# A two-layer diffusion trunk on 8 cores: x's second half, pooling's groups and two sets of constants change their places in the queues

## The chip, the cores and the metric

The kernel runs on the 8 cores of one Trainium2 chip, one program for all of them. The cores don't exchange anything: cores 0 to 3 compute four context sequences of 256 tokens each, cores 4 to 7 one sample of 1024 tokens each. So every core has 1024 tokens. The metric is device time in microseconds of the slowest core, as the median of several runs; less is better.

## The reference, cut to what matters

```python
def _layer(x, mod, s0, rotate, ...):                       # DEPTH = 2 layers, D_MODEL = 1024
    sh1, sc1, ga1, sh2, sc2, ga2 = jnp.split(mod, 6, axis=-1)   # mod = silu(c) @ w_ada + b_ada
    h = _rms_norm(x, g_norm1) * (1.0 + sc1) + sh1
    proj = h @ w_in                                        # 11 groups of 256 columns
    a, uv, p, r = jnp.split(proj, [2 * GROUP_W, 4 * GROUP_W, 5 * GROUP_W], axis=-1)
    ya = _conformer_conv(a, ...)
    yb = _chunk_gmlp(uv, gmlp_ws, gmlp_b)                  # u * (ws @ v + b)
    yc = _multiscale_pool(p, pool_w, pool_scale)
    yd, s_new = _retention(r, ...)                         # queries and keys of 2 directions, with rope
    x = x + ga1 * (jnp.concatenate([ya, yb, yc, yd], axis=-1) @ w_out)
    h = _rms_norm(x, g_norm2) * (1.0 + sc2) + sh2
    gt, up = jnp.split(h @ w_ffn_in, 2, axis=-1)
    return x + ga2 * ((jax.nn.silu(gt) * up) @ w_ffn_out), s_new
```

What the change touches is the head of a layer: the norm and modulation of x that give h, the keys' and queries' projections with rope, the projection p of the pooling branch, and the constants of the gate (ws and b).

## The kernel before, in words

Everything lies transposed, features on the 128 partitions and tokens along a row. x is xT, eight tiles (kt 0 to 7) of 128 features by 1024 tokens in f32; the tokens are worked on in two halves of 512. h is hT in bf16.

**Order.** Each engine has its own program, written out by hand, and runs it strictly in that order; semaphores join them. Matmul results go to PSUM through small rings of tiles: `big` has three, `duo` and `turn` two, `solo` one. A ring's tile is taken again when its reader has copied it out. Two engines issue transfers: POOL issues the weights, chunk by chunk in the order of `_chunk_order` (w_ada, w_rk, w_rq, pool, vv, two w_ada, and so on), each as soon as PE has read what lay in its slot, and casts f32 to bf16 on the way; SP issues x, small f32 tables and the outputs.

**The head of layer 0.** Four chunks of w_ada are multiplied with silu(c) (`pe_mod`) and finished on DVE (`dve_mod_fin`, signal `mod_done`), in the order `FIRST_MODS`, 2, 3, 0, 1. The norm of a half is: ScalarE squares (`act_sq`, L831), DVE adds in pairs (`dve_pairs`, L1139), PE sums over features (`pe_stats`, L472), ScalarE takes the root (`act_rs`, L840 and L843), DVE scales (`dve_scale`, L1149) and ScalarE shifts into hT (`act_shift`, L851). For the second half of tokens POOL does five of the eight scales (`SCALE_POOL`, L1491).

**The 16 units** (`UNITS`, `pe_heads`). A unit u is one head's keys or queries for one half of tokens: u0 to u3 the keys (w_rk, four heads that land one by one), u4 to u7 the queries (w_rq), both on tokens 0 to 511; u8 to u15 the same on tokens 512 to 1023. A unit is eight matmuls (`pe_project`, L483), two multiplies on DVE (L1187, L1188), one rope matmul (L489), which PE issues behind the next unit's projection, and a copy on ScalarE (L879). In between stand the stats of the second half (behind the unit `STATS_AT`, 4 in layer 0 and 1 in layer 1), its squares on ScalarE in layer 0 (behind the copies of u1 and u2), its pair sums on DVE (behind u2 and u3), its scales (`SCALE_DVE`) and its shifts (`SHIFT_AT`), in layer 0 at u5 to u7, in layer 1 at u3 to u6.

**Behind the units.** `pe_pool_proj` has four groups of eight matmuls (two column tiles by two halves, L483 too), copied out on ScalarE (L893). Then come the values (`pe_values`, L536) with four key transposes among them, the conv branch, attention, the gates (`pe_gate`, L713), the output projection and the feed-forward.

**Constants.** `spbf` holds in front conv_pw, wsT and pool_bd (640 KB in bf16), and behind them the identity and the rope permutation. `sp32` holds small vectors, then gb_tab (the gate's bias), then the decay and edge tables.

SP's order at the start is the small vectors, the rope factors, x's first half in two transfers, and then:

```python
            e.wait_ge(*w_here(('ada', 0, FIRST_MODS[3])))
            for k in range(2):
                e.dma_start(out=xT[:, 1, 4 * k:4 * k + 4, :], ...).then_inc(x_in[1][k].mark(), 16)
            e.wait_ge(head_in[1][3].sem, head_in[1][3].at(0))
            e.dma_start(out=sp[:, small_cols:NS], in_=d_sp[:, small_cols:NS]).then_inc(tab_in.mark(), 16)
```

Of the kernel before, what the change touches and what calls it, by code (L numbers as in the profile page):

```python
# [25 lines left out]
STATS_AT = (4, 1)  # L26
SCALE_DVE = ({5: 1, 6: 4, 7: 7}, {3: 1, 4: 4, 5: 7})
SCALE_POOL = (0, 2, 3, 5, 6)
SHIFT_AT = ({5: (0, 1, 2), 6: (3, 4, 5), 7: (6, 7)}, {3: (0, 1), 4: (2, 3), 5: (4, 5), 6: (6, 7)})
# [207 lines left out]
def _emit(counts, final):  # L237
# [13 lines left out]
    with contextlib.ExitStack() as st:  # L251
# [120 lines left out]
        tab_in = Sig(prog, "tab_in", 16)  # L372
        sb_in = Sig(prog, "sb_in", 16)
# [118 lines left out]
        def pe_heads(e, l):  # L492

            for u, (s, h, half) in enumerate(UNITS):
                name = ('rk', l) if s == 0 else ('rq', l)
                if half == 0:
                    e.wait_ge(head_in[s][h].sem, head_in[s][h].at(l))
                wv = wview(name)
                pe_project(e, lambda kt: wv[:, h, kt, :], l, 0, half, 'qk', l, s, h, half, fine=(s == 0 and h == 0), ring=qk_ring[u])
                if u == 0:  # L500
                    e.wait_ge(rope_in.sem, rope_in.at())
                if u > 0:
                    pe_rope(e, l, u - 1)
                if u == STATS_AT[l]:
                    pe_stats(e, l, 0, 1)
                if u == 14:
                    pe_mod(e, l, 4 + 3 * l)

        def pe_pool_proj(e, l):

            wv = wview(('pool', l))
            e.wait_ge(*w_here(('pool', l)))
            for ti in range(2):
                for half in range(2):
                    pe_project(e, lambda kt: wv[:, kt, ti * 128:(ti + 1) * 128], l, 0, half, 'p', l, ti, half)
                    if (ti, half) == (0, 0):
                        pe_rope(e, l, 15)
            pe_mod(e, l, 5 + 3 * l)

        def pe_key_transpose(e, l, h):  # L520
            if h == 0:
                e.wait_ge(*qk_copied(l, 15))
                e.wait_ge(sb_in.sem, sb_in.at())
            pT = turn.take(e, 'tp', l, h).bitcast(BF16)
            for c in range(8):
                cs = slice(c * 128, (c + 1) * 128)
                ins = e.transpose(out=pT[:, cs], in_=QK[:, 0, h, cs], identity=ident)
            ins.then_inc(turn.full.mark('tp', l, h), 1)
# [179 lines left out]
        def pe_gate(e, l, ti, half):  # L708
            pst = duo.take(e, 'gate', l, ti, half)
            for c4 in range(4):  # L710
                for hl in range(2):
                    h = 2 * ti + hl
                    ins = e.matmul(pst[hl * 64:(hl + 1) * 64, c4 * 128:(c4 + 1) * 128], lhsT=vv[:, half * 4 + c4, h * 64:(h + 1) * 64],  # L713
                                   rhs=wsT[:, l, h, :], start=True, stop=True, tile_position=(0, hl * 64))
            ins.then_inc(duo.full.mark('gate', l, ti, half), 1)
# [82 lines left out]
        def tensor(e):  # L798
# [5 lines left out]
            for l in range(DEPTH):  # L804
                pe_heads(e, l)
                pe_pool_proj(e, l)
# [65 lines left out]
        def act_heads(e, l):  # L872
            for u, (s, h, half) in enumerate(UNITS):
                if u == STATS_AT[l]:
                    act_rs(e, l, 0, 1)
                for kt in SHIFT_AT[l].get(u, ()):
# [4 lines left out]
                if l == 0 and u in (1, 2):  # L881
                    for kt in range(4 * u - 4, 4 * u):
# [4 lines left out]
        def act_pool_values(e, l):  # L887
            if l == 0:
                e.wait_ge(pad_zero.sem, pad_zero.at('p'))
            for ti in range(2):  # L890
                for half in range(2):
                    e.wait_ge(big.full.sem, big.full.at('p', l, ti, half))
                    e.activation(out=pp[:, ti, 2 * half:2 * half + 2, 8:264],  # L893
                                 in_=big.of('p', l, ti, half)[:].rearrange("p (s x) -> p s x", s=2), func=AF.Copy).then_inc(
                        big.by_act.mark('p', l, ti, half), 1)
# [181 lines left out]
        def scalar(e):  # L1077
# [13 lines left out]
            for l in range(DEPTH):  # L1091
                act_heads(e, l)
                act_pool_values(e, l)
# [86 lines left out]
        def dve_heads(e, l):  # L1180
            e.wait_ge(rope_tab.sem, rope_tab.at(l))
            for u, (s, h, half) in enumerate(UNITS):
# [6 lines left out]
                if l == 0 and u in (2, 3):  # L1189
                    dve_pairs(e, 0, 0, 1, 4 * u - 8, 4 * u - 6)  # L1190
                if u in SCALE_DVE[l]:
                    dve_scale(e, l, 0, 1, SCALE_DVE[l][u])
# [107 lines left out]
        def dve_gate(e, l, ti, half):  # L1300
            e.wait_ge(duo.full.sem, duo.full.at('gate', l, ti, half))
            e.tensor_tensor(out=s_gmlp[:, ti, HS[half]].rearrange("p (c i) -> p c i", c=4),
# [228 lines left out]
        def gpsimd(e):  # L1531
# [3 lines left out]
            for i in range(len(chunks)):  # L1535
# [3 lines left out]
                elif chunks[i] == ('rq', 0):  # L1539
# [8 lines left out]
        def sync(e):  # L1548
            small_cols = SP32_OFF['gb_tab'][0]
            e.dma_start(out=sp[:, 0:small_cols], in_=d_sp[:, 0:small_cols]).then_inc(sp_in.mark(), 16)  # L1550
# [3 lines left out]
            e.wait_ge(*w_here(('ada', 0, FIRST_MODS[3])))  # L1554
# [3 lines left out]
            e.dma_start(out=sp[:, small_cols:NS], in_=d_sp[:, small_cols:NS]).then_inc(tab_in.mark(), 16)  # L1558
            for l in range(DEPTH):
# [5 lines left out]
                for i in (1, 3, 5, 7):  # L1565
                    e.wait_ge(*step_done(l, i))
                e.dma_start(out=d_st[l].rearrange("p (a b) -> p a b", a=4), in_=kept).then_inc(st_out.mark(l), 16)
# [196 lines left out]
```

## Time and profile before

| | |
|---|---|
| median of 3 runs | 821.45 us (820.53 to 823.97) |
| the profiled execution | 823.34 us |
| its span on the slowest core (core 6) | 820.1 us |
| spans of the eight cores | 818.3 to 820.1 us |
| mean granted TensorE clock of the cores | 0.982 to 0.996 |
| PE, matmuls | 751.6 us, 92% of the span |
| DVE | 390.7 us, 48% |
| ScalarE (ACT) | 313.2 us, 38% |
| POOL | 128.7 us, 16% |

The span goes from the first to the last instruction of a core; the 3.2 us between it and the execution's time lie around it. A busy share is that of the whole span, and PE's 92% is spread unevenly: it is nearly idle in the first 40 us. In a timeline a line is a run of like instructions: its start, its length, the engine, the source line, what is written from what, and in brackets the idle time ahead of it with what ended that. L numbers are lines of the kernel before.

### The profile page before, as it was taken

The numbers are of one execution on the slowest core, as the hardware profiler recorded it, in microseconds if no ns is written. First come the engines' busy times: TensorE is split into PE (matmuls) and PEld (weight loads), VectorE is DVE, ScalarE is ACT, GpSimd is POOL, SyncE is SP. The second block draws the span as 40 slices with busy tenths as digits, with TensorE's granted clock in tenths as the row PEclk, the third lists the DMA queues.
The fourth block names the chain that finished last, engine by engine and source line by source line (L and its number), as shares of the span: only waits on it lengthen the run. The fifth ranks groups of instructions, "written<-read, shape, count | busy, mean of one in ns | idle before, by whom it ended". The sixth has DMA issues, their size and how long they took to land.

```text
span 820.1 us, 13422 instructions; the slowest of 8 cores (818.3 to 820.1 us)
## 1 busy us (share of the span) xinstructions
PE 751.6 (92%) x4722; PEld 349.6 (43%) x4800; DVE 390.7 (48%) x637; ACT 313.2 (38%) x531; POOL 128.7 (16%) x162
## 2 busy tenths in 40 slices
PE   0378999999999999999999999999999999999994
PEld 0133445444444444444444454544444444444441
DVE  3346465767554646521337465767653222211244
ACT  2255454968611111131225336787921111111211
POOL 1214431201010101011124070300100000001100
PEclk9999999999999999999999999999999999999997
DMA  9999991797999999469999983492984646259994
GB/s 180 165 215 181 164 168 48 109 165 129 143 144 151 152 154 153 71 79 154 152 143 140 157 143 75 56 152 45 148 132 62 95 61 88 36 74 145 154 177 149
DMA packets 33310, 104.73 MB, mean 128 GB/s; under 512 B 2272, under 2 KB 3040, under 8 KB 32736
## 3 DMA queue, kind: packets, MB, share of 16 engines
q0 software_dynamic: 28928, 92.22, 75.8%
q1 hardware_dynamic: 4320, 11.67, 4.7%
q8 instruction: 41, 0.67, 0.3%
q14 instruction: 21, 0.17, 0.1%
HBM read 190.84 MB, written 5.24 MB: 239 GB/s over the span
## 4 chain that ended last, share of the span: by engine, by line
PE 80%; DMA 6%; DVE 5%; issue 5%; ACT 4%; DVEq 0%; POOL 0%; ACTq 0%; POOLq 0%
PE ps L483 47%; PE ps L792 18%; PE ps L761 4%; PE ps L536 3%; DMA wring<-w_rq 3%; DMA wring<-w_ada 3%; PE ps L613 2%; DVE ntmp L1149 1%; DVE xT_sb L1378 1%; PE ps L472 1%; PE ps L489 1%; PE ps L596 1%; PE ps L636 1%; DVE xT_sb L1155 1%; DVE ntmp L1278 0%
## 5 line engine op out<-in xcount | busy, mean ns | idle before, releaser
L483 PE MATMUL ps<-hT,wring 128*128 128x512 bf16 x1936 | 440.4, 381 | 12.3 <-ACT hT L851 3.1
L483 PEld LDWEIGHTS ps<-hT,wring 128*128 128x128 bf16 x1984 | 192.1, 98 | 246.5 <-issue 23.4
L792 PE MATMUL ps<-arena,wring 128*128 128x512 bf16 x690 | 152.1, 379 | 0.8
L1387 DVE TENSOR_TENSOR arena<-ps,arena 128x512 bf16<-128x512 f32 x88 | 60.8, 691 | 170.5 <-PE ps L483 166.2
L1058 ACT ACTIVATE arena<-ps 128x512 f32<-128x512 f32 x88 | 52.6, 597 | 223.8 <-PE ps L483 223.7
L1378 DVE SCALAR_TENSOR_TENSOR xT_sb<-ps,mod,xT_sb 128x512 f32<-128x512 f32 x64 | 48.0, 750 | 130.0 <-PE ps L792 110.1
L792 PEld LDWEIGHTS ps<-arena,wring 128*128 128x128 bf16 x704 | 68.7, 98 | 83.5 <-issue 0.9
L831 ACT ACTIVATE sqb<-xT_sb 128x512 bf16<-128x512 f32 x80 | 46.6, 621 | 126.0 <-DVE xT_sb L1378 110.6
L761 PE MATMUL ps<-yTm,wring 128*128 128x512 bf16 x250 | 57.0, 379 | 1.2 <-DVE yTm L1310 0.8
L1125 DVE CUSTOM_DVE_ANT_0 yTm<-yTm,arena,sp_sb 128x1024 bf16<-128x1024 bf16 x44 | 54.6, 1277 | 0.0
L1483 POOL DMA_DIRECT2D wring<-w_ffo x32 | 22.8, 714 | 190.0 <-PE ps L792 98.8
L1483 POOL DMA_DIRECT2D wring<-w_ffi x22 | 15.8, 716 | 201.1 <-PE ps L483 137.7
L851 ACT ACTIVATE hT<-ntmp,mod 128x512 bf16<-128x512 f32 x54 | 36.7, 713 | 26.3 <-DVE ntmp L1149 13.2
L1149 DVE SCALAR_TENSOR_TENSOR ntmp<-xT_sb,modA,rs_n 128x512 f32<-128x512 f32 x54 | 40.9, 799 | 5.3 <-ACT rs_n L843 3.8
L761 PEld LDWEIGHTS ps<-yTm,wring 128*128 128x128 bf16 x256 | 24.8, 98 | 30.5 <-issue 1.2
L464 PE MATMUL ps<-wring,silu_c 128*32 128x128 bf16 x192 | 5.4, 280 | 34.2 <-DMA wring<-w_ada 34.2
L1187 DVE TENSOR_TENSOR arena<-ps,arena 128x512 bf16<-128x512 f32 x32 | 22.0, 688 | 23.4 <-PE ps L483 22.7
L879 ACT ACTIVATE arena<-ps 128x512 bf16<-128x512 f32 x32 | 19.0, 594 | 32.3 <-PE ps L489 32.1
L536 PE MATMUL ps<-wring,hT 128*128 128x512 bf16 x122 | 28.6, 379 | 0.7 <-ACT arena L893 0.3
L1320 DVE TENSOR_TENSOR arena<-ps,dmaskT 128x512 bf16<-128x512 f32 x32 | 20.5, 683 | 17.2 <-PE ps L596 17.2
L1139 DVE TENSOR_TENSOR sqb<-sqb 128x512 bf16<-128x512 bf16 x40 | 16.1, 419 | 22.5 <-ACT sqb L831 22.5
L1483 POOL DMA_DIRECT2D yTm<-w_ada x15 | 10.8, 722 | 80.3 <-PE ps L483 80.3
(150 smaller groups left out, 568.1 us busy)
## 6 DMA issues: line engine op xcount, KB each, us to landing
wring<-w_ffi POOLq DMA_DIRECT2D x22, 1024.0 KB, 12.2
wring<-w_ffo POOLq DMA_DIRECT2D x32, 704.0 KB, 9.4
yTm<-w_ada POOLq DMA_DIRECT2D x15, 1024.0 KB, 13.0
wring<-w_ada POOLq DMA_DIRECT2D x6, 1024.0 KB, 21.7
wring<-w_dg POOLq DMA_DIRECT2D x4, 1088.0 KB, 20.5
xT_sb<-xT SPq DMA_DIRECT2D x4, 1024.0 KB, 13.4
wring<-w_wo POOLq DMA_DIRECT2D x4, 1024.0 KB, 17.9
yT<-xT_sb SPq DMA_DIRECT2D x16, 256.0 KB, 6.0
```

Source lines behind the costliest of these rows:

```text
L483: ins = e.matmul(pst[:], lhsT=wv_kt(kt), rhs=hT[:, kt, HS[half]], start=(kt == 0), stop=(kt == 7))
L536: ins = e.matmul(pst[:], lhsT=hT[:, kt, c * 128:(c + 1) * 128], rhs=wv[:, kt, :], start=(kt == 0), stop=(kt == 7))
L761: ins = e.matmul(pst[:], lhsT=wv[ct // 4][:, kt, (ct % 4) * 128:(ct % 4 + 1) * 128], rhs=yT[:, kt, HS[half]], start=(kt == 0), stop=(kt == 7))
L792: ins = e.matmul(pst[:], lhsT=wv[:, j, :], rhs=act[:, j, HS[half]], start=(j == 0), stop=(j == 21))
L831: e.activation(out=sqb[:, kt, :], in_=xT[:, half, kt, :], func=AF.Square).then_inc(sq_done.mark(l, w, half, kt), 1)
L851: e.activation(out=hT[:, kt, HS[half]], in_=ntmp[:, kt % 4, :], func=AF.Identity, bias=mod_l[l][:, 24 * w + kt:24 * w + kt + 1], scale=mod ...
L1058: e.activation(out=sgt[:, n % 2, :], in_=big.of('G', l, j, half)[:], func=AF.Silu).then_inc(big.by_act.mark('G', l, j, half), 1)
L1125: ins = e.tensor_tensor_reduce(out=wv[:, q, :], in0=wv[:, q, :], in1=silu_row, scale=1.0, scalar=spc('b_fm', 48 * l + cc * 4 + q), op0=ALU ...
L1149: e.scalar_tensor_tensor(out=ntmp[:, kt % 4, :], in0=xT[:, half, kt, :], scalar=modA_l[l][:, 8 * w + kt:8 * w + kt + 1], in1=rs_n[:, half, ...
L1378: e.scalar_tensor_tensor(out=xT[:, half, ct, :], in0=pst[:], scalar=mod_l[l][:, gate + ct:gate + ct + 1], in1=xT[:, half, ct, :], op0=ALU. ...
L1387: e.tensor_tensor(out=act[:, j, HS[half]], in0=big.of('Up', l, j, half)[:], in1=sgt[:, n % 2, :], op=ALU.mult).then_inc(big.by_dve.mark('U ...
L1483: e.dma_start(out=homes[slot_of[i]][:, 0:n], in_=d_w[name[0]][_chunk_row(name)], max_dma_last_dim=8192).then_inc(slot_in[slot_of[i]].mark( ...
```

## The change

1. SP asks for x's second half when the third modulation result is finished on DVE, instead of when the fourth chunk of w_ada has landed.
2. In layer 0 the squares of the second half stand behind the copies of u0 and u1, its pair sums behind DVE's u1 and u2, its stats behind u2; scales and shifts stand where layer 1 has them.
3. In both layers pooling's two groups on tokens 0 to 511 are run between u7 and u8, on PE and on ScalarE; u7's rope matmul stands between them. The two groups on the second half stay behind u15.
4. The front part of spbf is issued on POOL behind the chunk w_gu of layer 0 instead of behind w_rq. The wait for it stands ahead of the first gate instead of ahead of the first key transpose.
5. gb_tab is no longer part of SP's table transfer: it has one of its own behind the second step of the state, with a signal gb_in that DVE waits for at the first gate.

The diff, cut to its core:

```diff
-STATS_AT = (4, 1)
-SCALE_DVE = ({5: 1, 6: 4, 7: 7}, {3: 1, 4: 4, 5: 7})
+STATS_AT = (2, 1)
+SCALE_DVE = {3: 1, 4: 4, 5: 7}
-SHIFT_AT = ({5: (0, 1, 2), 6: (3, 4, 5), 7: (6, 7)}, {3: (0, 1), 4: (2, 3), 5: (4, 5), 6: (6, 7)})
+SHIFT_AT = {3: (0, 1), 4: (2, 3), 5: (4, 5), 6: (6, 7)}
...
             for u, (s, h, half) in enumerate(UNITS):
                 name = ('rk', l) if s == 0 else ('rq', l)
+                if u == 8:
+                    pe_pool_proj(e, l, 0)
...
-                if u > 0:
+                if u % 8:
                     pe_rope(e, l, u - 1)
...
-        def pe_pool_proj(e, l):
+        def pe_pool_proj(e, l, half):
             wv = wview(('pool', l))
-            e.wait_ge(*w_here(('pool', l)))
+            if half == 0:
+                e.wait_ge(*w_here(('pool', l)))
             for ti in range(2):
-                for half in range(2):
-                    pe_project(e, lambda kt: wv[:, kt, ti * 128:(ti + 1) * 128], l, 0, half, 'p', l, ti, half)
-                    if (ti, half) == (0, 0):
-                        pe_rope(e, l, 15)
-            pe_mod(e, l, 5 + 3 * l)
+                pe_project(e, lambda kt: wv[:, kt, ti * 128:(ti + 1) * 128], l, 0, half, 'p', l, ti, half)
+                if ti == 0:
+                    pe_rope(e, l, 8 * half + 7)
+            if half:
+                pe_mod(e, l, 5 + 3 * l)
...
                 e.wait_ge(*qk_copied(l, 15))
-                e.wait_ge(sb_in.sem, sb_in.at())
...
         def pe_gate(e, l, ti, half):
+            if (l, ti, half) == (0, 0, 0):
+                e.wait_ge(sb_in.sem, sb_in.at())
...
             for u, (s, h, half) in enumerate(UNITS):
+                if u == 8:
+                    act_pool(e, l, 0)
...
-                if l == 0 and u in (1, 2):
-                    for kt in range(4 * u - 4, 4 * u):
+                if l == 0 and u < 2:
+                    for kt in range(4 * u, 4 * u + 4):
                         act_sq(e, 0, 0, 1, kt)
...
-                if l == 0 and u in (2, 3):
-                    dve_pairs(e, 0, 0, 1, 4 * u - 8, 4 * u - 6)
+                if l == 0 and u in (1, 2):
+                    dve_pairs(e, 0, 0, 1, 4 * u - 4, 4 * u - 2)
...
-                elif chunks[i] == ('rq', 0):
+                elif chunks[i] == ('gu', 0):
                     e.dma_start(out=sb[:, 0:rope_cols], in_=d_bf[:, 0:rope_cols]).then_inc(sb_in.mark(), 16)
...
-            e.wait_ge(*w_here(('ada', 0, FIRST_MODS[3])))
+            e.wait_ge(mod_done.sem, mod_done.at(0, FIRST_MODS[2]))
...
-            e.dma_start(out=sp[:, small_cols:NS], in_=d_sp[:, small_cols:NS]).then_inc(tab_in.mark(), 16)
+            e.dma_start(out=sp[:, tab_cols:NS], in_=d_sp[:, tab_cols:NS]).then_inc(tab_in.mark(), 16)
...
                 for i in (1, 3, 5, 7):
                     e.wait_ge(*step_done(l, i))
+                    if (l, i) == (0, 1):
+                        e.dma_start(out=sp[:, small_cols:tab_cols], in_=d_sp[:, small_cols:tab_cols]).then_inc(gb_in.mark(), 16)
```

## Rows read from the trace of the kernel before

**Rows 1.** Page, part 4: the chain that ended last, shares by line.

```profile
PE ps L483 47%; PE ps L792 18%; PE ps L761 4%; PE ps L536 3%; DMA wring<-w_rq 3%; DMA wring<-w_ada 3%; PE ps L613 2%; DVE ntmp L1149 1%; DVE xT_sb L1378 1%; PE ps L472 1%; PE ps L489 1%; PE ps L596 1%; PE ps L636 1%; DVE xT_sb L1155 1%; DVE ntmp L1278 0%
```

**Rows 2.** Timeline of PE, 39 to 95: start, length, line, count, idle before.

```profile
39.82 1.04 PE L464 MATMUL ps<-wring,silu_c 128*32 128x128 bf16 x32 [4.80 <-DMA wring<-w_ada]
41.72 5.45 PE L483 MATMUL ps<-hT,wring 128*128 128x512 bf16 x15 [0.86 <-DMA wring<-w_rk]
...
50.57 1.89 PE L483 MATMUL ps<-hT,wring 128*128 128x512 bf16 x8 [1.25 <-DMA wring<-w_rk]
...
55.01 2.71 PE L483 MATMUL ps<-hT,wring 128*128 128x512 bf16 x8 [2.33 <-DMA wring<-w_rq]
...
57.94 1.72 PE L472 MATMUL ps<-sqb,ones_bf 128*128 128x512 bf16 x4
...
66.07 0.81 PE L483 MATMUL ps<-hT,wring 128*128 128x512 bf16 x3
...
71.51 2.62 PE L483 MATMUL ps<-hT,wring 128*128 128x512 bf16 x8
...
88.45 5.34 PE L483 MATMUL ps<-hT,wring 128*128 128x512 bf16 x24
...
94.51 1.67 PE L536 MATMUL ps<-wring,hT 128*128 128x512 bf16 x7 [0.16 <-ACT arena L893]
```

**Rows 3.** Timeline of PE in layer 1, two units in a row.

```profile
446.38 1.89 PE L483 MATMUL ps<-hT,wring 128*128 128x512 bf16 x8
...
448.32 1.89 PE L483 MATMUL ps<-hT,wring 128*128 128x512 bf16 x8
```

**Rows 4.** Timeline of ScalarE, 50 to 71.

```profile
50.74 2.19 ACT L831 ACTIVATE sqb<-xT_sb 128x512 bf16<-128x512 f32 x4 [0.42 <-DMA xT_sb<-xT]
52.84 0.58 ACT L879 ACTIVATE arena<-ps 128x512 bf16<-128x512 f32 x1
55.94 2.19 ACT L831 ACTIVATE sqb<-xT_sb 128x512 bf16<-128x512 f32 x4 [2.52 <-DMA xT_sb<-xT]
...
69.85 0.71 ACT L851 ACTIVATE hT<-ntmp,mod 128x512 bf16<-128x512 f32 x1
```

**Rows 5.** SP's L1556, x's second half: starts, then us to landing.

```profile
L1556 SPq DMA_DIRECT2D xT_sb<-xT x2: 328/445/562, 39.6 to 40.0; - x2
...
DMA to landing us min/median/max: 11.0/13.4/15.8
```

**Rows 6.** Stretch 54 to 58: busy of five engines; granted clock, DMA share, GB/s.

```profile
54.00:58.00 4.00, 2.99 (x10) 1.18 (x11) 1.09 (x3) 2.06 (x4) 0.00 (x0) 0.74 1.08 152
```

**Rows 7.** Timeline of DVE at 35.6, the third modulation result.

```profile
35.62 0.16 DVE L1109 TENSOR_TENSOR mod<-mod_t,sp_sb 128x4 f32<-128x4 f32 x1
```

**Rows 8.** DMA queue of SP, 43 to 44: packets, MB, share of time.

```profile
q1 hardware_dynamic: 2, 0.02, 4.8%
```

**Rows 9.** DMA queue of POOL, 48 to 49.

```profile
q0 software_dynamic: 34, 0.06, 42.9%
```

**Rows 10.** L1480, third head of w_rk, with its landing.

```profile
L1480 POOL DMA_DIRECT2D wring<-w_rk x1: 558/558/558, 24.0 to 24.0; - x1
...
DMA to landing us min/median/max: 21.1/21.1/21.1
```

**Rows 11.** Groups by line, PE, 43.2 to 44: count, busy us, mean ns.

```profile
L483 PE MATMUL ps<-hT,wring 128*128 128x512 bf16 x4 | 1.9, 626 | 0.0
```

**Rows 12.** L1483, w_pool of layer 0, with its landing.

```profile
L1483 POOL DMA_DIRECT2D wring<-w_pool x1: 536/536/536, 35.6 to 35.6; - x1
...
DMA to landing us min/median/max: 33.1/33.1/33.1
```

**Rows 13.** DMA issues, spbf's front part: count, size, us to landing.

```profile
spbf_sb<-spbf POOLq DMA_DIRECT2D x1, 640.0 KB, 33.6
```

**Rows 14.** Timeline of POOL behind the issue of w_gu.

```profile
141.16 1.98 POOL L1510 TENSOR_TENSOR arena<-arena 128x1084 f32<-128x1084 f32 x1 [29.11 <-DVE yTm L1236]
```

**Rows 15.** L713, matmuls of the gates: durations in ns, first and last start.

```profile
L713 PE MATMUL ps<-spbf_sb,arena x32: 219/219/243, 155.1 to 161.7; 128*64 128x128 bf16 x32
```

More of the change, by code:

```diff
@@ L372, in _emit @@
         tab_in = Sig(prog, "tab_in", 16)
+        gb_in = Sig(prog, "gb_in", 16)
         sb_in = Sig(prog, "sb_in", 16)
@@ L805, in tensor @@
                 pe_heads(e, l)
-                pe_pool_proj(e, l)
+                pe_pool_proj(e, l, 1)
                 pe_values(e, l)
@@ L873, in act_heads @@
             for u, (s, h, half) in enumerate(UNITS):
+                if u == 8:
+                    act_pool(e, l, 0)
                 if u == STATS_AT[l]:
                     act_rs(e, l, 0, 1)
-                for kt in SHIFT_AT[l].get(u, ()):
+                for kt in SHIFT_AT.get(u, ()):
                     act_shift(e, l, 0, 1, kt)
@@ L885, in act_heads, with act_pool, act_values @@
                     act_decay(e, 0, u - 11)
-        def act_pool_values(e, l):
-            if l == 0:
+        def act_pool(e, l, half):
+            if l == 0 and half == 0:
                 e.wait_ge(pad_zero.sem, pad_zero.at('p'))
             for ti in range(2):
[L891 to L895, printed above, removed]
+                e.wait_ge(big.full.sem, big.full.at('p', l, ti, half))
+                e.activation(out=pp[:, ti, 2 * half:2 * half + 2, 8:264],
+                             in_=big.of('p', l, ti, half)[:].rearrange("p (s x) -> p s x", s=2), func=AF.Copy).then_inc(
+                    big.by_act.mark('p', l, ti, half), 1)
+        def act_values(e, l):
             for c in range(8):
@@ L1092, in scalar @@
                 act_heads(e, l)
-                act_pool_values(e, l)
+                act_pool(e, l, 1)
+                act_values(e, l)
                 act_conv_gate(e, l)
@@ L1188, in dve_heads @@
                 e.tensor_tensor(out=pst[:], in0=pst[:], in1=cosT[:, HS[half]], op=ALU.mult).then_inc(qk_rot.mark(l, u), 1)
-                if l == 0 and u in (2, 3):
-                    dve_pairs(e, 0, 0, 1, 4 * u - 8, 4 * u - 6)
-                if u in SCALE_DVE[l]:
-                    dve_scale(e, l, 0, 1, SCALE_DVE[l][u])
+                if l == 0 and u in (1, 2):
+                    dve_pairs(e, 0, 0, 1, 4 * u - 4, 4 * u - 2)
+                if u in SCALE_DVE:
+                    dve_scale(e, l, 0, 1, SCALE_DVE[u])
                 if u == 14:
@@ L1301, in dve_gate @@
             e.wait_ge(duo.full.sem, duo.full.at('gate', l, ti, half))
+            if (l, ti, half) == (0, 0, 0):
+                e.wait_ge(gb_in.sem, gb_in.at())
             e.tensor_tensor(out=s_gmlp[:, ti, HS[half]].rearrange("p (c i) -> p c i", c=4),
@@ L1549, in sync @@
             small_cols = SP32_OFF['gb_tab'][0]
+            tab_cols = SP32_OFF['diffT'][0]
             e.dma_start(out=sp[:, 0:small_cols], in_=d_sp[:, 0:small_cols]).then_inc(sp_in.mark(), 16)
```

## The prediction

> **What bounds the kernel now.** I read the chain that ended last first: it runs almost wholly through PE's matmuls, and what it has of DMA lies in the first 55 us, at w_ada and w_rq [rows 1]. So I read the head of the kernel in PE's order of time [rows 2] and kept one milestone, the first matmul on values (L536), which PE reaches at 94.51. What comes behind it is left alone by the change but for two small transfers, so a microsecond won or lost before the milestone is a microsecond of the whole. The reader should look at the gaps ahead of it. Units u0 to u3 need w_rk's four heads and u4 to u7 w_rq's: PE stands still for u3 until 50.57 and for u4 until 55.01. u8 is the first unit of the second token half. It starts at 66.07, and the next project starts only at 71.51, so one unit takes 5.4 us where a unit's step is 1.94 (446.38 to 448.32 in layer 1 [rows 3]); in layer 1 the second half never waits. The cause is in ScalarE's order of time [rows 4]: the squares of x's second half run at 50.74 and, after its second part has landed, at 55.94, and the last hT of that half is written from 69.85. x's parts landed 11.0 us after 39.65 and 15.8 us after 39.98, at 50.6 and 55.8 [rows 5]. PE's granted clock averages 0.74 between 54 and 58 [rows 6], which is the half level, 1.2 GHz, for a part of it: u4, at 55.01 after a gap of 2.3 us, takes 2.71 us where u3 took 1.89, and u9 at 71.51 again takes 2.62 [rows 2]. Until units run at 1.89 again, at about 59.5, such a stretch costs some 1.7 us.
>
> **x sooner.** SP now waits for the third modulation result, which DVE wrote at 35.62 plus 0.16 [rows 7], and no longer for the fourth w_ada (PE used it at 39.82 [rows 2]). The issue moves from 39.65 to about 35.9, 3.8 us sooner. The first x packets move only at the end of 43 to 44 [rows 8], some 4.2 us after the issue, with the POOL queue full in both cases; so I take them at 40.1, and landings at 46.9 and 52.0. Beside x the POOL queue gets 0.06 MB a microsecond [rows 9], against 152 GB/s alone [rows 6]: two heads of 256 KB, w_rk's fourth and w_rq's first, took from 45.1 [rows 10] to 54.8, 9.7 us. Now w_rk's second and third stand in that place: first head at 41 as before, third at 41.0 + 9.7 = 50.7. The total of bytes ahead of w_rq is unchanged, so w_rq's first head stays near 54.5. This is the point on which I chose: x's gain is paid by w_rk, and u2 now starts at about 51.0 where it started at about 47.
>
> By the Trainium skill (DMA: Bandwidth & Descriptors, Queues, rings and completion order) each DMA engine takes turns between the queues it has work for, packet by packet, so x would share from its issue on. The 4.2 us until its first packets speak against that. What it would make of the time is the third rival.
>
> **Statistics sooner.** In layer 0 the stats matmuls follow u2's projection instead of u4's, and the squares stand behind the copies of u0 and u1 in ScalarE's order. That makes a new chain in place of the removed one: w_rk's third head, u2's projection, rope of u1 behind it, copy of u1, four squares, pair sum, stats, and in PE's queue u3 and all later units wait behind stats. Worked out: projection 1.9 at full clock [rows 2]; but PE comes to it from a standstill, and the matmuls at the start of the head, after one, take 626 ns [rows 11] at the half level, so up to 3.6. I take 2.7 for it: it ends at 53.7, with 52.9 and 54.6 as bounds. Rope and hand-over 0.3, copy 0.6 and squares 2.2 [rows 4], from the last square to the end of stats 1.5 as before (58.13 to 59.66 [rows 2, 4]), of which 0.5 overlaps the start of u3: 4.1 in all. u3 starts at 57.8 (bounds 57.0 and 58.7, plus whatever the landing moves). The DVE scales go to u3 to u5; five POOL multiplies and the shifts run beside PE's units, and from stats to the last hT the old chain took 10.9 us (59.66 to 70.56), so hT is complete near 69.
>
> **Pooling's first half between the halves.** Two groups of eight matmuls, 1.73 us each (three in 5.34, less the end that overlaps [rows 2]), move from behind u15 to ahead of u8. They add nothing and remove nothing in PE's work; they move its wait for hT back by 3.5 us. u8 then comes at 57.8 + 5 x 1.94 + 3.5 + 1.7 for the clock = 72.7, behind hT at 69 with 3.7 us to spare, so the wait at u8 goes, and most likely the second fall of the clock with it. Their weights must be there at 69. w_pool landed at 35.6 + 33.1 = 68.7 [rows 12], which would be just late; with the constants taken from ahead of it (640 KB [rows 13], some 4.1 us at the queue's pace) it lands near 64.6. In layer 1 w_pool is not late and no wait for hT exists, so the same move is worth 0, with bounds of 0.5 either way for a changed order of copies on ScalarE.
>
> **Constants later.** The 640 KB go behind the gates' weights, issued at about 112, ahead of 29 us in which the POOL queue stands idle [rows 14], and are first needed at the gate matmuls at 155 [rows 15]. Cost 0. The new wait in PE's queue stands before the gate, with the gate and all behind it queued; if they came late it would cost all of that, but over 40 us lie between, and a transfer of this size took 33.6 even in the full queue [rows 13]. gb_tab, 256 KB on SP behind the second state step, is needed at the same place. Cost 0. What SP holds behind it, the state's output, is needed far later. Dropping the wait ahead of the key transposes removes nothing, since the constants are asked for right behind w_rq and are there after 33.6 us [rows 13], and the transposes come after 94.51. The loads that hang on u11 and u15 (w_conv, w_dg) are issued up to 2.5 us later, behind a queue with 4 us less in it: 0.
>
> **The sum.** Before, from u9's start to the milestone 94.51 - 71.51 = 23.0. Of it 0.7 was the half clock of u9 and 3.5 the two groups that are now earlier, leaving 18.8. After: u3's start 57.8, u3 to u8 six steps 11.6, two groups 3.5, the rest 18.8: 91.7; plus 1.75 for a half-clock stretch after a gap of some 3.5 us in PE (as after 55.01) gives 93.45. That is 1.0 us sooner than 94.51. On the profiled execution's own 823.34 (span 820.1) it makes 822.3; the median of the three runs is 821.45, and I forecast **820.4**.
>
> **Rivals.** (a) The clock holds or PE is little late: u2 at full clock and no half-clock stretch behind stats. u3 at 57.0, milestone 57.0 + 33.9 = 90.9, 3.6 us sooner: 817.8. For it: not all stretches with gaps lost the clock; the gap before u3 at 50.57 did not. Against it: the gap of 2.3 us before 55.01 did. If besides w_rk's third head lands at 49 or sooner, the gain passes 4.1 us. (b) Slower: w_rk is squeezed harder than its neighbours were, third head at 53, u2 in half clock. Its projection ends at 56.8, u3 starts at 60.9, milestone 60.9 + 33.9 + 1.75 = 96.55, 2.0 us later: 823.5. It decides from a third head at about 51.8 with u2 cold; each microsecond beyond costs one, as stats stand in PE's order ahead of units whose operands are there. For it: w_rk's fourth head alone took 5.3 us beside x. Past 4.1 us of loss it would take a head at 55, which no row suggests. (c) x's packets mix in at once: the fourth w_ada, with some 2.4 us of its own packets left at 35.9, needs about 6, so hT's second four tiles come 4 us later and u0 ends near 49. The heads of w_rk are still there by 51, u1 and u2 run dense to 53.2, u3 starts at 57.3 and the milestone is 92.95: 819.9. The Trainium skill's rule (DMA: Bandwidth & Descriptors) would come out so. (d) The issue comes sooner but the landing does not (50.6 and 55.8 again): squares end at 58.1, u3 starts at 59.1, milestone 94.75 with one half-clock stretch: 821.7.
>
> **Chances.** Forecast 0.45, (a) 0.25, (b) 0.15, (c) 0.10, (d) 0.05. A measurement of this kernel can tell about 0.5%, 4.1 us, from no change; only the far tail of (a) and of (b) passes that: faster 0.10, same 0.85, slower 0.05. The range takes in (a) to (b) and the spread of the runs shown: 817.3 to 824.0.
>
> **What would show it.** Right: x's issue at 36 and landings near 47 and 52; w_rk's third head near 51; PE idle ahead of stats with the squares as releaser; no wait of u8 for hT; first values matmul between 92 and 94. Wrong: a third head before 48 (larger gain), u8 or a pooling group waiting for w_pool or hT, a gate waiting for the constants, or layer 1's head of another length than before.

## The result, and the profile after

The changed kernel took 824.23 us (median of 17 runs) against 822.05 us for the kernel before, run beside it. The ratio is 1.0023, with a 95% interval of 1.0015 to 1.0030: 1.9 us slower. The ratio is that of the fast runs alone, while the medians also count three runs of the changed kernel (947 to 967 us) and one of the kernel before (852 us) that fell in a slower state. I had forecast 820.4 us, a gain of 1.0 us, and a range of 817.3 to 824.0. The time lies just above that range, and the sign is the other one. The kernel before itself read 822.05 here and 821.45 in the prediction, so 0.6 us of the distance is not the change's.

The page of the changed kernel, its span and part 4, to set beside [rows 1]:

```profile
span 823.0 us, 13421 instructions; the slowest of 8 cores (818.9 to 823.0 us)
...
PE 78%; DMA 7%; DVE 5%; issue 5%; ACT 4%; DVEq 0%; ACTq 0%; POOL 0%; POOLq 0%
PE ps L484 47%; PE ps L797 17%; PE ps L766 4%; PE ps L539 3%; DMA wring<-w_rk 3%; DMA wring<-w_ada 2%; PE ps L616 2%; DMA wring<-w_ffo 2%; DVE ntmp L1158 1%; DVE xT_sb L1389 1%; ACT sqb L836 1%; PE ps L490 1%; PE ps L473 1%; PE ps L599 1%; 
```

In the chain w_rk stands where w_rq stood, and ScalarE's squares (L836) are new in it. (After the change project is L484, rope L490, stats L473, values L539, w_ada's matmuls L465, squares L836, copies L886, shifts L856.) PE's order of time on the slowest core, core 2, to set beside [rows 2]:

```profile
38.67 1.05 PE L465 MATMUL ps<-wring,silu_c 128*32 128x128 bf16 x32 [4.98 <-DMA wring<-w_ada]
42.09 3.19 PE L484 MATMUL ps<-hT,wring 128*128 128x512 bf16 x7 [2.37 <-ACT hT L856]
48.75 3.56 PE L484 MATMUL ps<-hT,wring 128*128 128x512 bf16 x8 [3.47 <-DMA wring<-w_rk]
...
52.37 1.89 PE L484 MATMUL ps<-hT,wring 128*128 128x512 bf16 x8
...
54.94 0.38 PE L473 MATMUL ps<-sqb,ones_bf 128*128 128x512 bf16 x1 [0.46 <-DVE sqb L1148]
55.97 0.38 PE L473 MATMUL ps<-sqb,ones_bf 128*128 128x512 bf16 x1 [0.66 <-DVE sqb L1148]
57.50 0.38 PE L473 MATMUL ps<-sqb,ones_bf 128*128 128x512 bf16 x1 [1.15 <-DVE sqb L1148]
58.53 0.38 PE L473 MATMUL ps<-sqb,ones_bf 128*128 128x512 bf16 x1 [0.65 <-DVE sqb L1148]
58.76 3.37 PE L484 MATMUL ps<-hT,wring 128*128 128x512 bf16 x8
...
71.28 1.89 PE L484 MATMUL ps<-hT,wring 128*128 128x512 bf16 x8
...
73.22 5.34 PE L484 MATMUL ps<-hT,wring 128*128 128x512 bf16 x23
...
95.42 0.82 PE L539 MATMUL ps<-wring,hT 128*128 128x512 bf16 x3
```

What was meant to happen did: the first pooling group starts at 71.28, the second group, u8 and u9 are the block from 73.22, and none of them waits for hT. The milestone is at 95.42 all the same. The loss lies ahead: u1 starts only at 48.75 and takes 3.56 us, the half clock; then PE waits four times for the squares' pair sums (0.46, 0.66, 1.15 and 0.65 us, 2.9 in all), and u3 takes 3.37 us. ScalarE on the same core, beside [rows 4]:

```profile
52.63 0.60 ACT L886 ACTIVATE arena<-ps 128x512 bf16<-128x512 f32 x1 [9.43 <-PE ps L490]
53.12 2.17 ACT L836 ACTIVATE sqb<-xT_sb 128x512 bf16<-128x512 f32 x4
55.20 0.59 ACT L886 ACTIVATE arena<-ps 128x512 bf16<-128x512 f32 x1
55.68 2.18 ACT L836 ACTIVATE sqb<-xT_sb 128x512 bf16<-128x512 f32 x4
```

ScalarE stood idle for 9.43 us ahead of the copy of u0, although half of x had been there since 45.8. Then it worked without a gap to 57.86. x's issue and landing, beside [rows 5], the first and second heads of w_rk, the third head, and the two DMA queues between 47 and 48, beside [rows 9]:

```profile
L1568 SPq DMA_DIRECT2D xT_sb<-xT x2: 328/561/794, 34.5 to 34.9; - x2
...
DMA to landing us min/median/max: 11.3/13.4/15.4
```

```profile
L1491 POOL DMA_DIRECT2D wring<-w_rk x2: 533/540/548, 22.1 to 22.6; - x2
...
DMA to landing us min/median/max: 19.4/22.6/25.9
```

```profile
L1491 POOL DMA_DIRECT2D wring<-w_rk x1: 558/558/558, 23.1 to 23.1; - x1
...
DMA to landing us min/median/max: 28.0/28.0/28.0
```

```profile
q1 hardware_dynamic: 31, 0.23, 63.8%
q0 software_dynamic: 37, 0.07, 43.1%
```

The second head was issued at 22.6 and landed 25.9 us later, at 48.5; the third came at 51.1. In the kernel before u0 and u1 were one block of 15 matmuls from 41.72, with no wait between them [rows 2]. x (q1) now moves while this head is due, and takes three quarters of the bytes, in 31 packets against 37 of POOL's queue (q0).

**The measure used below.** The fourth w_ada's matmuls start up to 1.6 us apart from one execution to another (mean of the cores), so each kernel is read by the length of its head: from the start of the fourth w_ada's matmuls (39.82 in [rows 2]) to the first values matmul, mean of the eight cores of its profiled execution. It was 54.26 us before and 56.31 after, +2.05. What comes behind it was 725.39 us before and 725.86 after, and between 724.9 and 725.4 in each experiment, whether the constants were late in it or not. From layer 1's first rope matmul to its first values matmul it is 37.66 us before and 37.75 after. So the rest of the kernel, with layer 1, the constants and w_conv and w_dg in it, took no part that these profiles show.

Inside the head, in us from the start of the fourth w_ada's matmuls, mean of the cores (the third column is an experiment of the next section):

| | before | after | after, squares ahead |
|---|---|---|---|
| w_rk's first head lands | 1.78 | 5.05 | 5.90 |
| w_rk's second head lands | 3.74 | 9.75 | 9.74 |
| w_rk's third head lands | 6.47 | 12.25 | 12.10 |
| w_rq's first head lands | 15.48 | 15.59 | 15.44 |
| the last stats matmul starts | 19.28 | 19.77 | 17.34 |
| the first values matmul | 54.26 | 56.31 | 53.16 |

The stats, which the change was to bring sooner, did not come sooner at all: 19.77 against 19.28. And u3 and u4, which stood ahead of them, now stand behind.

### The profile page after: what moved, and what is told of

The parts are those of the page before. It is cut to its first block, busy times and chain, and to the rows that moved or that the text cites. A ratio compares the mean times of both kernels' runs of the same rounds, so it can differ in the third digit from the quotient of the medians.

```text
span 823.0 us, 13421 instructions; the slowest of 8 cores (818.9 to 823.0 us)
## 1 busy us (share of the span) xinstructions
PE 752.0 (91%) x4720; PEld 349.6 (42%) x4800; DVE 390.9 (47%) x637; ACT 312.6 (38%) x531; POOL 128.4 (16%) x162
## 4 chain that ended last, share of the span: by engine, by line
PE 78%; DMA 7%; DVE 5%; issue 5%; ACT 4%; DVEq 0%; ACTq 0%; POOL 0%; POOLq 0%
PE ps L484 47%; PE ps L797 17%; PE ps L766 4%; PE ps L539 3%; DMA wring<-w_rk 3%; DMA wring<-w_ada 2%; PE ps L616 2%; DMA wring<-w_ffo 2%; DVE ntmp L1158 1%; DVE xT_sb L1389 1%; ACT sqb L836 1%; PE ps L490 1%; PE ps L473 1%; PE ps L599 1%; PE ps L639 1%
## 5 line engine op out<-in xcount | busy, mean ns | idle before, releaser
L484 PE MATMUL ps<-hT,wring 128*128 128x512 bf16 x1934 | 440.8, 382 | 11.5 <-DMA wring<-w_rk 3.5
L484 PEld LDWEIGHTS ps<-hT,wring 128*128 128x128 bf16 x1984 | 192.3, 98 | 244.7 <-issue 22.1
L836 ACT ACTIVATE sqb<-xT_sb 128x512 bf16<-128x512 f32 x80 | 46.6, 621 | 122.8 <-DVE xT_sb L1389 111.4
L856 ACT ACTIVATE hT<-ntmp,mod 128x512 bf16<-128x512 f32 x54 | 36.7, 712 | 25.7 <-DVE ntmp L1158 12.8
L465 PE MATMUL ps<-wring,silu_c 128*32 128x128 bf16 x192 | 5.4, 280 | 33.1 <-DMA wring<-w_ada 33.1
L886 ACT ACTIVATE arena<-ps 128x512 bf16<-128x512 f32 x32 | 19.0, 595 | 42.1 <-PE ps L490 41.9
L539 PE MATMUL ps<-wring,hT 128*128 128x512 bf16 x122 | 28.6, 379 | 0.6 <-ACT arena L906 0.3
## 6 DMA issues: line engine op xcount, KB each, us to landing
wring<-w_ffi POOLq DMA_DIRECT2D x22, 1024.0 KB, 10.9
```

What stands on the lines that cost most here:

```text
L484: ins = e.matmul(pst[:], lhsT=wv_kt(kt), rhs=hT[:, kt, HS[half]], start=(kt == 0), stop=(kt == 7))
L539: ins = e.matmul(pst[:], lhsT=hT[:, kt, c * 128:(c + 1) * 128], rhs=wv[:, kt, :], start=(kt == 0), stop=(kt == 7))
L836: e.activation(out=sqb[:, kt, :], in_=xT[:, half, kt, :], func=AF.Square).then_inc(sq_done.mark(l, w, half, kt), 1)
L856: e.activation(out=hT[:, kt, HS[half]], in_=ntmp[:, kt % 4, :], func=AF.Identity, bias=mod_l[l][:, 24 * w + kt:24 * w + kt + 1], scale=mod ...
```

## The experiments

"x" is SP's earlier issue, "statistics" the move of stats, squares, pairs, scales and shifts in layer 0. Ratios are against the kernel before on the same chip.

| kernel | head, us | median, us | before beside it | ratio (95%) |
|---|---|---|---|---|
| before | 54.26 | | | |
| after | 56.31 | 824.23 | 822.05 | 1.0023 (1.0015 to 1.0030) |
| after, statistics back | 53.74 | 821.35 | 821.35 | 0.9999 (0.9990 to 1.0008) |
| after, x back | 55.54 | 822.47 | 821.35 | 1.0018 (1.0009 to 1.0026) |
| after, both back | 51.70 | 819.20 | 821.35 | 0.9968 (0.9957 to 0.9979) |
| after, squares ahead of copies | 53.16 | 820.33 | 821.35 | 0.9989 (0.9980 to 0.9998) |
| before, pooling's groups alone | 55.12 | 821.76 | 821.10 | 1.0012 (1.0001 to 1.0022) |
| before, x alone | 56.32 | 825.29 | 821.10 | 1.0047 (1.0033 to 1.0062) |
| after, constants back | 55.91 | 823.11 | 821.10 | 1.0023 (1.0014 to 1.0033) |
| squares ahead, stats behind u3 | 53.63 | 821.62 | 821.10 | 1.0004 (0.9994 to 1.0013) |
| after, scales and shifts late | 55.52 | 823.58 | 821.24 | 1.0027 (1.0016 to 1.0038) |
| squares ahead, scales and shifts late | 52.66 | 819.96 | 821.24 | 0.9993 (0.9984 to 1.0002) |
| both back, shifts spread | 51.55 | 818.90 | 821.24 | 0.9969 (0.9956 to 0.9981) |

### One part back at a time

**Statistics back**, x and the rest as after:

```diff
-STATS_AT = (2, 1)
+STATS_AT = (4, 1)
...
-                if l == 0 and u < 2:
-                    for kt in range(4 * u, 4 * u + 4):
+                if l == 0 and u in (1, 2):
+                    for kt in range(4 * u - 4, 4 * u):
...
-                if l == 0 and u in (1, 2):
-                    dve_pairs(e, 0, 0, 1, 4 * u - 4, 4 * u - 2)
+                if l == 0 and u in (2, 3):
+                    dve_pairs(e, 0, 0, 1, 4 * u - 8, 4 * u - 6)
```

with the scales and shifts of layer 0 at u5 to u7 again.

> The changed kernel with squares, pair sums, stats, scales and shifts of layer 0 where they stood before (squares behind the copies of u1 and u2, stats behind u4); x is still asked for sooner, pooling's first half still stands ahead of u8. Read by the first values matmul, mean of the eight cores: 93.95 before, 95.05 after the change. Theory S (the stats chain in PE's order is what costs): u3 and u4 no longer stand behind stats; squares end near 60, u5 starts near 60.8, hT is whole near 71.6 and u8 starts there: 92.4, 1.5 us sooner than before, median near 820.5. Theory X (x beside w_rk is what costs): the keys' heads come as late as in the changed kernel, so the milestone stays at 95 and the median near 824. Theory C (constants or layer 1): 824 as well, with the milestone alone moved.

Measured: the head is 53.74, 2.6 us shorter than after, and the time is that of the kernel before (820.5 was expected). The stats explain most of it. After, the last stats matmul starts 19.8 us into the head (mean), here 21.3. It is only 1.5 us sooner with the change, while two units of 1.94 us have moved behind it: 3.9 - 1.5 = 2.4 us lost.

**x back**, statistics sooner:

```diff
-            e.wait_ge(mod_done.sem, mod_done.at(0, FIRST_MODS[2]))
+            e.wait_ge(*w_here(('ada', 0, FIRST_MODS[3])))
```

> The changed kernel with SP waiting again for the fourth w_ada before it asks for x's second half; stats still behind u2. Theory S: w_rk's heads come at 43.5 to 50.4 again, but the last four squares now wait for x until 55.8 and end at 58, so stats end near 59.3 and hold u3 as long as in the changed kernel: milestone 95 to 96, median 824 to 825. Theory X: the milestone goes back to 94 or below, median 822 or less.

Measured: a head of 55.54 and 822.47 us, 1.5 to 2.5 us less than expected, and a milestone of 93.99 where I had 95 to 96. The result lies between the two theories: I had not counted that x's earlier issue costs something of its own. The rope of u0 starts at 46.0 (mean of the cores) instead of 51.9, so w_rk's heads are early again; stats now wait for x instead, on core 7 (PE, with one row of ScalarE at the end):

```profile
53.87 0.59 PE L473 MATMUL ps<-sqb,ones_bf 128*128 128x512 bf16 x1 [4.33 <-DVE sqb L1148]
...
58.79 3.62 PE L484 MATMUL ps<-hT,wring 128*128 128x512 bf16 x8
```

```profile
52.05 2.19 ACT L836 ACTIVATE sqb<-xT_sb 128x512 bf16<-128x512 f32 x4 [3.76 <-DMA xT_sb<-xT]
```

**Both back**; of the change the pooling groups and the later constants are left (the two diffs above together):

> Both undone: x asked for as before, stats behind u4; what is left of the change is pooling's first half ahead of u8 in both layers and the later constants. Theory S and my view of the pooling groups: stats end at 59.5, u5 to u7 and the two groups fill the time to 69, u8 starts at 70.6 when hT is whole, nothing else moves: milestone 91.4, 2.5 us sooner than before, median 819.5. Theory C: the median stays above 822 though the milestone falls. If the pooling groups bring nothing: milestone 94, median 822.

Measured: a head of 51.70, and 0.32% faster than the kernel before (0.21 to 0.43). PE on core 1:

```profile
52.30 1.89 PE L484 MATMUL ps<-hT,wring 128*128 128x512 bf16 x8 [1.38 <-DMA wring<-w_rq]
...
56.23 0.38 PE L473 MATMUL ps<-sqb,ones_bf 128*128 128x512 bf16 x1 [0.66 <-DVE sqb L1148]
56.61 1.89 PE L484 MATMUL ps<-hT,wring 128*128 128x512 bf16 x8
...
63.53 1.89 PE L484 MATMUL ps<-hT,wring 128*128 128x512 bf16 x8 [0.52 <-ACT arena L886]
...
66.44 5.34 PE L484 MATMUL ps<-hT,wring 128*128 128x512 bf16 x24 [0.52 <-ACT arena L886]
```

The first group starts at 63.53; the block of 24 from 66.44 is the second group, u8 and u9. All run at full clock, with x and statistics where they were before. So the groups, with the constants late, take the wait for hT away. On this base statistics sooner cost 3.8 us (55.54 - 51.70), x sooner 2.0 (53.74 - 51.70), and both together 4.6: the parts hide some of each other, since early squares want an early x.

### Where the chain of the early stats begins

**Squares ahead of the copies** of u0 and u1 on ScalarE, all else as after. The copies keep their order; only their place against the squares changes.

```diff
+                if l == 0 and u < 2:
+                    for kt in range(4 * u, 4 * u + 4):
+                        act_sq(e, 0, 0, 1, kt)
                 e.wait_ge(rope_done.sem, rope_done.at(l, u))
                 e.activation(out=QK[:, s, h, HS[half]], ...)
-                if l == 0 and u < 2:
-                    for kt in range(4 * u, 4 * u + 4):
-                        act_sq(e, 0, 0, 1, kt)
```

> The changed kernel with each group of four squares ahead of the copy of its unit (u0, u1) in ScalarE's order instead of behind it; nothing else. Theory S, and that ScalarE's serial run of two copies and eight squares behind the rope of u0 is its long part: the squares run when x lands, at 46 and 51, end at 53.5, stats no longer wait; u3 starts near 55.2 instead of 58.8: milestone near 91.5, 3.5 us below the changed kernel, median near 820. Theory X: w_rk's second head stays late at 48.6 and the milestone stays above 94.5. If stats wait for DVE and not for ScalarE: u3 at 57.5 or later.

Measured: a head of 53.16, 3.15 us less than after, with three lines moved. On core 4, PE and then ScalarE (in this run the copies are L889):

```profile
54.29 0.59 PE L473 MATMUL ps<-sqb,ones_bf 128*128 128x512 bf16 x2
56.11 0.71 PE L473 MATMUL ps<-sqb,ones_bf 128*128 128x512 bf16 x2 [1.23 <-DVE sqb L1148]
56.68 1.89 PE L484 MATMUL ps<-hT,wring 128*128 128x512 bf16 x8
```

```profile
46.31 2.19 ACT L836 ACTIVATE sqb<-xT_sb 128x512 bf16<-128x512 f32 x4 [3.19 <-DMA xT_sb<-xT]
52.61 0.60 ACT L889 ACTIVATE arena<-ps 128x512 bf16<-128x512 f32 x1 [4.12 <-PE ps L490]
53.10 2.18 ACT L836 ACTIVATE sqb<-xT_sb 128x512 bf16<-128x512 f32 x4
```

The first four squares now run at 46.31, as soon as x is there, in time in which ScalarE was idle; PE waits 1.23 us for pair sums instead of 2.9, and u3 runs at full clock, on all eight cores, where after it ran at the half level on five of them. The last stats matmul starts at 55.8 (mean) instead of 58.5. This shows the copy of u0 as what held the first squares. That w_rk's second head stands behind this copy is read from the waits above (3.47 us on PE, 9.43 on ScalarE), not from a run of its own. The second four squares still stand behind it, and the kernel is still not as good as both back.

**Squares ahead, and stats behind u3** (`STATS_AT = (3, 1)` on top of it):

> Squares ahead of the copies, as in the run that gave a milestone of 91.6, and stats of layer 0 behind u3 instead of u2. Theory S: there PE still stood 1.2 us ahead of the third stats matmul; with u3 in between it does not: milestone near 90.8, median near 819.5. If instead the scales on DVE at u3, which wait for the root of the sum, hold the multiplies of u4: 91.6 or more.

Measured: 53.63, half a microsecond longer than with stats behind u2, where I had expected it shorter. The milestone came at 92.15, not 90.8. The rival held. PE no longer waits for pair sums on any core, which saves 1.23 us. But behind the stats it now waits 2.5 us (mean of the cores) for DVE ahead of rope matmuls, where it waited 1.1 with stats behind u2, as the scale at u3 waits for the root of the sum. On core 4:

```profile
62.26 0.38 PE L490 MATMUL ps<-arena,spbf_sb 128*128 128x512 bf16 x1 [1.12 <-DVE ps L1197]
```

### The other parts alone

**Pooling's groups between the halves**, put into the kernel before, with its order of constants:

```diff
-STATS_AT = (2, 1)
+STATS_AT = (4, 1)
...
-                elif chunks[i] == ('gu', 0):
+                elif chunks[i] == ('rq', 0):
```

(a diff against after; x, squares, scales and gb_tab are as before too).

> The kernel before with pooling's first-half groups ahead of u8 and nothing else of the change: x, stats and both sets of constants stand where they stood. With the constants behind the gates' weights this gave a first values matmul at 89.9 (mean of the cores) and a ratio of 0.997. Theory K (moving the 640 KB from ahead of w_pool is a condition, not a detail): w_pool lands near 68.5, the first group waits for it where it would have begun at 63.5 to 67, milestone 93 to 93.5, median 821. Theory P (the groups alone make the gain): milestone 90, median 819.

Measured: a head of 55.12 and a milestone of 93.54. The waits are where they were feared; on all eight cores the first group starts 0.3 to 0.4 us after w_pool has landed. On core 5, with w_pool's landing:

```profile
66.41 3.57 PE L483 MATMUL ps<-hT,wring 128*128 128x512 bf16 x8 [3.83 <-DMA wring<-w_pool]
```

```profile
L1491 POOL DMA_DIRECT2D wring<-w_pool x1: 533/533/533, 32.8 to 32.8; - x1
...
DMA to landing us min/median/max: 33.2/33.2/33.2
```

w_pool was issued at 32.8 and came 33.2 us later, at 66.0; with the constants behind it, in the kernel with both parts back, it took 26.6 us (33.4 to 60.0 on core 1). The late constants (both sets) are worth 3.4 us here (55.12 - 51.70), and without them the groups bring nothing.

**Constants back** in the changed kernel (the second hunk above, and gb_tab issued with the decay tables again):

> The changed kernel with both sets of constants back where they were issued before. In the changed kernel the first pooling group runs at 69 to 72, by when w_pool is there either way. Theory K says: the constants matter only for a kernel that is early enough, so the milestone stays within 0.4 us of 95.05 and the median near 824. If the later constants had cost something behind the milestone (the stretch from the milestone to the end is 725.9 in the changed kernel, 725.4 before), that stretch falls by more than 0.5 us and the median to 823 or less.

Measured: the same ratio as after, 1.0023, and a head shorter by 0.4. What comes behind the head is 725.19 instead of 725.86, as in the experiments that keep the constants late, so it says nothing against them. Only one core of eight waited for w_pool, 1.8 us. In the changed kernel the first group starts at 70.9 (mean of the cores), 6.1 us behind that of the kernel with both parts back (64.8), so w_pool may come later without being late.

**x sooner**, put into the kernel before:

```diff
             # kernel before
-            e.wait_ge(*w_here(('ada', 0, FIRST_MODS[3])))
+            e.wait_ge(mod_done.sem, mod_done.at(0, FIRST_MODS[2]))
```

> The kernel before with SP's wait changed alone, so that x's second half is asked for about 3.8 us sooner. Theory X2 (x takes its bytes from w_rk, and the squares cannot start before the copies that wait for the keys): x lands near 46 and 51, w_rk's second head near 48.5, and the stats end no sooner than before, 59 to 60; milestone 94.5 to 95, median 822 to 823. If sooner x made hT sooner, as it was meant to: milestone 91 to 92, median 819.

Measured: a head of 56.32 as expected, but a median of 825.29, 0.47% slower and 2 to 3 us more than expected. Its profiled execution was the quickest of its runs, at 823.66, so the head read from it may be short. On core 7:

```profile
46.20 6.22 PE L483 MATMUL ps<-hT,wring 128*128 128x512 bf16 x16 [6.65 <-DMA wring<-w_rk]
...
67.69 0.81 PE L483 MATMUL ps<-hT,wring 128*128 128x512 bf16 x3
...
71.70 0.38 PE L483 MATMUL ps<-hT,wring 128*128 128x512 bf16 x1 [0.81 <-ACT hT L851]
...
73.12 3.02 PE L483 MATMUL ps<-hT,wring 128*128 128x512 bf16 x8
```

u0 starts at 46.20 instead of 41.72 [rows 2]. And u8 still waits for hT (67.69 to 72.6): stats stand behind u4, so x's early landing frees nothing. It is all price and no gain, and the costlier of the two parts that were put into the kernel before by themselves. Statistics alone were not run there; on the base with both back they cost more than x did.

### The rest of the head

**Scales and shifts late** (at u5 to u7, as before), stats sooner:

```diff
-SCALE_DVE = {3: 1, 4: 4, 5: 7}
+SCALE_DVE = ({5: 1, 6: 4, 7: 7}, {3: 1, 4: 4, 5: 7})
...
-SHIFT_AT = {3: (0, 1), 4: (2, 3), 5: (4, 5), 6: (6, 7)}
+SHIFT_AT = ({5: (0, 1, 2), 6: (3, 4, 5), 7: (6, 7)}, {3: (0, 1), 4: (2, 3), 5: (4, 5), 6: (6, 7)})
```

> The changed kernel with DVE's scales at u5 to u7 and the shifts of layer 0 at u5 to u7, as before; stats stay behind u2. The measure is the head's length, from the start of the fourth modulation's matmuls to the first values matmul, mean of the cores: 54.3 before, 56.3 in the changed kernel. In the changed kernel the steps of u4 to u7 add up to 8.9 us on the slowest core where four full steps are 7.8. Theory D (scales beside u3 to u5 set DVE behind PE right after the stats): the head gets about 1 us shorter, 55.3, ratio to the kernel before 1.001. Rival: the same scales hold PE at u5 to u7 instead, by the ring that waits for a copy behind the shifts: 56 to 56.5, ratio 1.002.

Measured: the head is 0.8 shorter, the time is not (1.0027). Behind the stats one wait was changed for the other: 0.8 us for DVE ahead of ropes (mean of the cores) is gone, and 0.8 us for ScalarE's copies has come, which is the rival's mechanism. The last stats matmul also starts 0.5 us sooner in the head in this profile.

**Squares ahead and scales late** together, both diffs above:

> Squares ahead of the copies and scales and shifts late, both on the changed kernel. Squares first alone gave a head of 53.2. Theory D: 52.2 to 52.5, ratio 0.998. Rival: 53 to 53.5, ratio 0.999.

Measured: 52.66 against 52.2 to 52.5 expected, ratio 0.9993 against 0.998. The early statistics, repaired as far as I know how, reach the kernel before and not more than that.

**Both back, with the shifts spread** (2, 3, 3 at u5, u6, u7), to remove the two waits of 0.52 us for ScalarE at 63.53 and 66.44 above:

```diff
-SHIFT_AT = ({5: (0, 1, 2), 6: (3, 4, 5), 7: (6, 7)}, {3: (0, 1), 4: (2, 3), 5: (4, 5), 6: (6, 7)})
+SHIFT_AT = ({5: (0, 1), 6: (2, 3, 4), 7: (5, 6, 7)}, {3: (0, 1), 4: (2, 3), 5: (4, 5), 6: (6, 7)})
```

> The version that beats the kernel before so far (x as before, stats behind u4, pooling's groups ahead of u8, constants late; head 51.7, ratio 0.997) with the shifts of layer 0 spread as two, three and three over u5, u6 and u7 instead of three, three and two. There each pooling group waited 0.52 us for a copy of ScalarE that stands behind the shifts. If those waits are what is left: head 51 or a little less. If hT's last tile is then the later one (the shift of tile 7 has POOL's and DVE's scales ahead of it either way): 51.7 or more.

Measured: 51.55 against 51.70, ratio 0.9969 against 0.9968, the same. The two waits for ScalarE (1.0 us, mean of the cores) went, and those for DVE ahead of ropes grew from 0.3 to 0.8. These two kernels are the best: 2.2 and 2.3 us faster than the kernel before, and by the ratios some 0.5% faster than the changed one.

## Why the prediction missed

**Held.** x's issue at 34.5 (forecast 35.9; this execution ran 1.15 ahead, by the fourth w_ada), its first packets some 4 us later, landings at 45.8 and 50.3 (46.9 and 52.0). w_pool landed at 62.1 (64.6), the constants are waited for nowhere, the wait for hT is gone, layer 1 is as long as before. w_rq's first head came 15.6 us behind the fourth w_ada, before 15.5. (The 29 us of [rows 14] are time without an instruction on POOL, the engine, which is not yet an idle DMA queue; nothing hung on it.) The pooling groups and the constants did what was said of them: the prediction took out a wait of 3.5 us and 0.7 for the clock at u9, and the kernel with both parts back, which has these two parts alone, gained 2.6 us of head; 1.0 us of what it did not gain went to its new waits for ScalarE's copies.

**The step that failed** is the start of the new chain. The prediction let it run "w_rk's third head, u2's projection, rope of u1 behind it, copy of u1, four squares". It gave the second head no price beyond x's gain being paid by w_rk, and put only one group of squares on the path. In ScalarE's order the copy of u0 stands ahead of both groups. So the chain starts one unit sooner, at w_rk's second head (48.5): u1 at half clock 3.56, rope of u0, and then copy, four squares, copy, four squares in one piece from 52.63 to 57.86. The third head, at 51.1, held nobody there: u2 followed u1 without a wait, as on all cores but core 6, which waited 1.0 us for it. (On cores 1 and 7 the first head came so late, at 46.4 and 47.6, that u0 and u1 ran in one block behind it.) On core 2 u3 began at 58.76. That is 2.1 us later than forecast once both are counted from the fourth w_ada (20.1 us behind it, against 57.8 - 39.82 = 18.0). Of it, 1.7 is there when u2 ends (15.6 against 53.7 - 39.82 = 13.9), and 0.6 is the copy of u1, which stands behind the first four squares; the rest of the chain was 0.2 quicker. Moving the squares alone gave 3.15 us back, which shows ScalarE's part in that step.

**What fed it.** w_rk was squeezed harder than forecast, from its first head on. The prediction had the first head "at 41 as before" and the third at 50.7, 1.2 and 10.9 us behind the fourth w_ada. On core 2 they came 2.8 and 12.4 behind it, over the cores 5.05 and 12.25. By the forecast's own pace, 9.7 us for two heads, the second would have been due 6.0 behind it; it came at 9.8.

**A smaller term.** From u3 to the milestone I had 35.65 (33.9 and 1.75 for the clock); it was 36.66, 1.0 more. The half clock was in it as forecast (u3 3.37 instead of 1.89). The remainder is separated only in part: DVE's scales now run beside u3 to u5, and one rope waited 0.56 us for DVE. Over the cores PE waits 0.8 us for DVE behind the stats, before it was 0.3; putting the scales back exchanges this for as much waiting for ScalarE. 2.1 and 1.0 are the 3.1 us between a forecast of -1.0 and a head of +2.05.

**The rivals.** (b) came nearest with 823.5 and the right kind of loss, stats standing in PE's order ahead of ready units, and half of its mechanism: w_rk was squeezed harder, the third head 12.4 us behind the fourth w_ada, nearer to its 13.2 (53 - 39.82) than to my 10.9. But no unit waited for that head on this core; u1 was in half clock and not u2, and the time was lost at the second head and in ScalarE's order. That its number is close is in part luck. (a) fell, as the clock did not hold: granted clock was 1.00 from 54 to 58 and 0.63 from 58 to 62. (d) fell with x's landings. (c) fell too: x's packets did not mix in at once. They moved first between 38 and 39, 8 of them, and none between 37 and 38. The Trainium skill (DMA: Bandwidth & Descriptors, Queues, rings and completion order) has each engine take turns between its queues packet by packet; the traces agree from then on (31 packets of x and 37 of POOL's queue between 47 and 48), and differ for the 4 us between issue and first packet.

**What the forecast should have asked.** I counted the removed wait and the new chain each by itself, and never what stats cost by standing ahead of u3 and u4. Where nothing waits for hT any longer, stats that move ahead of two units must end 3.9 us sooner to break even. In my own numbers they ended at about 58, where they had ended at 59.66. The same numbers put u5 at 57.8 + 3.9 = 61.7. In the kernel before it starts, right behind the stats, at 59.50:

```profile
59.50 1.89 PE L483 MATMUL ps<-hT,wring 128*128 128x512 bf16 x7
```

Even if u8 then waits for hT until 70.56, the milestone of the groups and the constants alone comes out at 70.56 + 1.94 + 18.8 = 91.3, where the whole change has 93.45. So my own numbers had this version 2.1 us better. On the chip it was 4.6 us of head better (56.31 - 51.70).

## What to carry to other kernels

Where an operation moves ahead of others in an in-order queue, it must be ready sooner by as much as the time of what it passes, unless something behind waits for its result; otherwise the engine waits in front of work that it could do. Follow such a chain back through every instruction ahead of it on each engine, the copies of the unit before among them, not only through the one it hangs on by data. And a transfer that is asked for sooner takes its bandwidth from what is due in that moment: here x sooner alone cost 0.47%, and the part worth keeping was the one that filled a wait with work that was ready.

## What the runs showed of the hardware that I had not expected

- x moves its first packets some 4 us after its issue, with POOL's queue full in both kernels: issued at 39.65, first packets at the end of 43 to 44 before [rows 5, 8]; issued at 34.5, first packets in 38 to 39 after.
- Beside x (rows of f32, no cast) POOL's casting queue got 0.07 MB in a microsecond where x got 0.23; alone it moved 0.18 (37 to 38). In packets they were near to even, 37 and 31, so x's packets carry more bytes each.
- Where x starts at 38 to 39, the first head of w_rk, then nearly in, lands anywhere from 41.5 to 47.6 on the eight cores, against 40.7 to 42.4 before. What decides it per core stays open.
- Behind 2.3 to 2.9 us of waits in two to four pieces among the stats matmuls, u3 ran at the half level on five cores (2.95 to 3.55 us) and at full clock on three (1.89), with nearly the same gaps: core 7's waits were 0.46, 0.66, 1.16 and 0.65, as core 2's, yet between 58 and 62 core 7 was granted 1.00 and core 2 0.63. With one wait of 1.23 us (squares ahead) all eight held full clock.
